# Four plain groups instead of eight in every gate/up stage, and a norm's factor moved to GpSimd

**Profile.** How to read it: one execution, slowest core, us unless ns; L and a number is a source line. 1 busy time by engine, 2 the same in 40 slices (tenths; PEclk the granted TensorE clock), 3 DMA queues, 4 the chain that set the end, 5 groups by cost and what they waited for, 6 DMA issues and landing times.

```text
span 2084.5 us, 38407 instructions
## 1 busy us (share of the span) xinstructions
PE 2054.6 (99%) x16054; PEld 1969.0 (94%) x16054; DVE 1316.8 (63%) x1878; ACT 971.3 (47%) x1643; POOL 147.5 (7%) x121
## 2 busy tenths in 40 slices
PE   8999999999999999999999999999999999999998
PEld 7999999998999999999999999999998788999886
DVE  5998621667585498985128898521763449898523
ACT  5465522436535545655224565522453454555412
POOL 0200000100051220000002000000000022000000
PEclk9999999999999999999999999999999999999999
DMA  4333433331110223324322333421332123333332
GB/s 121 109 102 102 117 98 90 77 82 52 50 32 2 62 79 114 102 82 139 97 58 72 102 109 95 139 84 53 93 86 64 51 62 88 105 107 97 119 99 77
DMA packets 329041, 180.63 MB, mean 87 GB/s; under 512 B 15849, under 2 KB 323344, under 8 KB 328878
## 3 DMA queue, kind: packets, MB, share of 16 engines
q1 hardware_dynamic: 327520, 175.30, 29.2%
q0 software_dynamic: 1024, 2.86, 0.6%
q10 hardware_dynamic: 334, 0.14, 0.0%
HBM read 176.16 MB, written 2.12 MB: 86 GB/s over the span
## 4 chain that ended last, share of the span: by engine, by line
PE 95%; DVE 3%; ACT 1%; issue 1%; DMA 1%; POOL 0%; SPq 0%; DVEq 0%; ACTq 0%
PE psum L701 39%; PE psum L1251 27%; PE psum L713 13%; PE psum L927 6%; PE psum L3075 1%; PE psum L3134 1%; DVE w_hl L565 1%; PE psum L3633 1%; PE psum L2536 1%; DMA stage<-ffn_w_gate 1%; PE psum L3649 0%; PE psum L3644 0%; PE psum L2548 0%; DVE rinv L1825 0%; PE psum L804 0%
## 5 line engine op out<-in xcount | busy, mean ns | idle before, releaser
L701 PE MATMUL psum<-x_hl,w_hl 128*128 128x264 f32 (+1 forms) x4080 | 550.9, 295 | 7.6 <-DVE w_hl L565 4.0
L701 PEld LDWEIGHTS psum<-x_hl,w_hl 128*128 128x128 f32 x4080 | 521.4, 189 | 30.0 <-DVE w_hl L565 9.3
L565 DVE TENSOR_TENSOR w_hl<-stage,w_hl 128x1024 fp32r<-128x1024 f32 (+1 forms) x198 | 275.6, 1392 | 374.9 <-ACT w_hl L558 374.9
L1251 PE MATMUL psum<-seven_x,w_hl 128*128 128x264 f32 (+1 forms) x2688 | 340.7, 282 | 0.0
L558 ACT ACTIVATE w_hl<-stage 128x1024 fp32r<-128x1024 f32 (+1 forms) x198 | 222.2, 1125 | 250.0 <-PE psum L701 99.0
L1251 PEld LDWEIGHTS psum<-seven_x,w_hl 128*128 128x128 f32 x2688 | 330.3, 188 | 0.0
L701 PE MATMUL psum<-acts,w_hl 128*128 128x264 f32 x2376 | 288.9, 284 | 0.0
L701 PEld LDWEIGHTS psum<-acts,w_hl 128*128 128x128 f32 x2376 | 288.6, 188 | 0.0
L1251 PE MATMUL psum<-x_hl,w_hl 128*128 128x264 f32 (+1 forms) x2016 | 262.2, 283 | 0.0
L1251 PEld LDWEIGHTS psum<-x_hl,w_hl 128*128 128x128 f32 x2016 | 251.3, 188 | 0.0
L713 PE MATMUL psum<-x_hl,w_hl 128*128 128x264 f32 (+1 forms) x1728 | 219.2, 286 | 0.7 <-DVE w_hl L565 0.5
(11 more groups left out here) (398 smaller groups left out, 2167.7 us busy)
## 6 DMA issues: line engine op xcount, KB each, us to landing
stage<-ffn_w_down SPq DMA_DIRECT2D x48, 704.0 KB, 4.6
stage<-ffn_w_gate SPq DMA_DIRECT2D x60, 512.0 KB, 3.8
stage<-ffn_w_up SPq DMA_DIRECT2D x60, 512.0 KB, 3.8
spare_stage<-ffn_w_gate SPq DMA_DIRECT2D x28, 512.0 KB, 3.8
spare_stage<-ffn_w_up SPq DMA_DIRECT2D x28, 512.0 KB, 3.8
stage<-odd_w_in SPq DMA_DIRECT2D x24, 512.0 KB, 3.9
stage<-ffn_w_down SPq DMA_DIRECT2D x22, 512.0 KB, 3.5
stage<-even_w_in SPq DMA_DIRECT2D x18, 512.0 KB, 3.9
```

The source lines that it names most:

```text
L565: dve.tensor_tensor(weights(core.w_hl[:, slot.ring, 1, :], *kind), weights(core.stage[:, slot.stage, :], *kind), weights(core.w_hl[:, slot ...
L701: op = pe.matmul(out, lhs, moving[:, moved, kt, t0:t0 + n], start=first and part + moved == 0, stop=last and part == 1)
L1251: op = pe.matmul(k.psum[:, bank, 0:w], k.w_hl[:, slot.ring, side, at:at + P], moving(moved, kt), start=start and kt + side + moved == 0, s ...
```

**Timings so far.**

| | before |
|---|---|
| median of three runs | 2084.97 us |
| profiled execution | 2086.23 us, span 2084.5 us |
| TensorE busy (PE) | 2054.6 us, 99% |
| VectorE busy (DVE) | 1316.8 us, 63% |
| ScalarE busy (ACT) | 971.3 us, 47% |
| GpSimd busy (POOL) | 147.5 us, 7% |
| granted TensorE clock, mean | 0.999 |
| share of PE in the chain that ended last | 95% |

**Task.**

```python
def swiglu(x, w_gate, w_up, w_down):        # 1024 -> 2816 -> 1024
    return (jax.nn.silu(x @ w_gate) * (x @ w_up)) @ w_down

f = swiglu(rms_norm(h, nw[0]), ffn_w_gate[layer, 0], ffn_w_up[layer, 0], ffn_w_down[layer, 0])
h = h + 0.5 * rms_norm(f, nw[1])
```

**Change tried.** A stage now has four plain groups (0 to 3), and 4 to 21 have seven products: 18 in place of 14. ScalarE copies the results of the four plain groups out of PSUM without `rinv`. During the later groups GpSimd multiplies `rinv` into gate and up, ScalarE applies silu, and GpSimd multiplies the two: three GpSimd operations of 128 x 528 for each plain group. GpSimd's two sums of quarters go to VectorE. All orders of work in the first four groups are written out anew. One quarter of x is no longer split, and its place serves as a second pair of weight stages. The tiles 5 and up of the activations are split at the end of group 21 and in the first slots of the down projection; before, 6 and up were split in groups 20 and 21. The core of the diff:

```diff
-SEVEN_FROM, SEVEN = 6, 14
-EARLY_KEPT = 6
+SEVEN_FROM = 4
+SEVEN = FT - SEVEN_FROM
+EARLY_KEPT, FREED_FIRST, KEEP_TILE = 5, 8, 5
...
-QUARTERS = 8
+QUARTERS = 7
...
-        self.x_hl = sb("x_hl", [P, 2, DT, TOK], F32R)
...
+        self.x_hl = sb("x_hl", [P, DT, 2, TOK], F32R)[:].rearrange("p k m t -> p m k t")
...
+        self.x_raw = self.at("x_raw", [P, DT, 2, TOK], self.x_at)[:, 0:DT // 2].rearrange("p k m t -> p (k m) t")
...
+        self.gates_raw = self.at("gates_raw", [P, SEVEN_TILE, TOK], self.arena)
...
-    if is_seven(n) and (n - SEVEN_FROM) % 2 == 0:
-        return core.spare[:, side, :]
-    return core.stage[:, slot.stage, 0:DT * P]
+    if n > SEVEN_FROM and (n - SEVEN_FROM) % 2 == 0:
+        return core.x_raw[:, :, TOK - (2 - side) * P:TOK - (1 - side) * P]
+    flat = core.spare[:, side, :] if n == SEVEN_FROM else core.stage[:, slot.stage, 0:DT * P]
...
-        if n < SEVEN_FROM:
-            pe.wait_ge(k.scaled, phase.evac0 + 2 * (n - 1))
-        else:
-            pe.wait_ge(k.act_full, phase.a0 + n - 1)
-            pe.wait_ge(k.x_lo, phase.x0 + QUARTERS)
+        pe.wait_ge(k.scaled, phase.evac0 + 2 * n - 3 + side)
...
+def banks_read(core, engine, phase, n):
+
+
+    if n < SEVEN_FROM + 2:
+        engine.wait_ge(core.scaled, phase.evac0 + 2 * (n - 1))
+    else:
+        engine.wait_ge(core.act_full, phase.seven0 + n - SEVEN_FROM - 1)
...
-    act.wait_ge(k.act_full, phase.a0 + t + 1)
+    if t < SEVEN_FROM:
+        act.wait_ge(k.x_summed, sums_before(phase) + SUMS + 3 * t + 3)
+    else:
+        act.wait_ge(k.act_full, phase.seven0 + t - SEVEN_FROM + 1)
     if t >= EARLY_KEPT:
-        act.wait_ge(k.slot_used, group_slots(phase, SEVEN_FROM + SEVEN - 1)[-1].count())
+        act.wait_ge(k.slot_used, group_slots(phase, FT - 1)[1 if t < FREED_FIRST else 3].count())
+        act.wait_ge(k.act_full, phase.seven0 + SEVEN - 1)
...
+def head_kept(core, act, phase, s):
+
+
+    k = core
+    n, r = s // 2, s % 2
+    slot = group_slots(phase, n)[r]
+    tile = k.acts_raw[:, n, :] if r else k.gates_raw[:, n, :]
+    act.wait_ge(k.slot_used, slot.count())
+    act.activation(token_cols(tile, phase.cols), bank_cols(k, slot.pair, phase.cols), ACT.Copy).then_inc(k.scaled, 1)
+
+
+def head_silu(core, act, phase, n):
+
+
+    k = core
+    act.wait_ge(k.x_summed, sums_before(phase) + SUMS + 3 * n + 1)
+    cols = token_cols(k.gates_raw[:, n, :], phase.cols)
+    act.activation(cols, cols, ACT.Silu).then_inc(k.gate_silu, 1)
...
+def scalar_head(core, act, phase):
+
+
+    k = core
+    groups_ahead_hi(k, act, phase, 4 - AHEAD)
+    head_kept(k, act, phase, 0)
+    head_kept(k, act, phase, 1)
+    weighted_tiles(k, act, phase)
+    head_kept(k, act, phase, 2)
+    head_kept(k, act, phase, 3)
+    load_table(k, act, ACT.Silu)
+    for s in (5, 6, 7):
+        groups_ahead_hi(k, act, phase, s - AHEAD)
+    x_high(k, act, phase, S_M7)
+    head_kept(k, act, phase, 4)
+    groups_ahead_hi(k, act, phase, 8 - AHEAD)
+    for q in (S_M6, S_M5, S_M3):
+        x_high(k, act, phase, q)
+    head_kept(k, act, phase, 5)
+    x_high(k, act, phase, 4 + A11)
+    x_high(k, act, phase, 4 + A12)
+    groups_ahead_hi(k, act, phase, 9 - AHEAD)
+    head_kept(k, act, phase, 6)
+    groups_ahead_hi(k, act, phase, 10 - AHEAD)
+    x_high(k, act, phase, 4 + A22)
+    head_kept(k, act, phase, 7)
...
+    scalar_head(k, act, phase)
+    for n in range(SEVEN_FROM, FT):
+        ends = n == FT - 1
         for r, slot in enumerate(group_slots(phase, n)):
-            s = slot.local
-            kept_first = is_seven(n) and (r == 2 or r == 1 and not is_seven(n + 1))
+            kept_first = r == 2 or ends and r
...
+            if ends and r == 2:
+                for t in range(EARLY_KEPT, FREED_FIRST):
+                    act_high(k, act, phase, t)
+            if ends and r == 3:
+                for t in range(FREED_FIRST, FT):
+                    act_high(k, act, phase, t)
+            groups_ahead_hi(k, act, phase, slot.local)
+            if not kept_first:
+                seven_kept(k, act, phase, n, r)
+            if r == 3 and 0 < n - SEVEN_FROM <= SEVEN_FROM:
+                head_silu(k, act, phase, n - SEVEN_FROM - 1)
+            if r == 3 and early_tile(n) is not None:
+                act_high(k, act, phase, early_tile(n))
...
+    groups_ahead_lo(k, dve, phase, 4 - AHEAD)
...
+    scaled_tiles(k, dve, phase)
+    quarter_sums(k, dve, phase, S_M7)
+    for s in (5, 6, 7):
+        groups_ahead_lo(k, dve, phase, s - AHEAD)
+    for which in (S_M5, S_M6, S_M3):
+        quarter_sums(k, dve, phase, which)
+    groups_ahead_lo(k, dve, phase, 8 - AHEAD)
+    weight_sums(k, dve, phase, SEVEN_FROM)
+    x_low(k, dve, phase, 4 + A11)
+    x_low(k, dve, phase, 4 + A12)
+    x_low(k, dve, phase, S_M6)
+    groups_ahead_lo(k, dve, phase, 9 - AHEAD)
+    x_low(k, dve, phase, S_M7)
+    groups_ahead_lo(k, dve, phase, 10 - AHEAD)
+    x_low(k, dve, phase, S_M5)
+    x_low(k, dve, phase, 4 + A22)
...
+    vector_head(k, dve, phase)
+    for n in range(SEVEN_FROM, FT):
+        for r in range(RING):
+            seven_outputs(k, dve, phase, n, r)
+            if n == SEVEN_FROM and r == 0:
+                x_low(k, dve, phase, S_M3)
+            if r == 1 and early_tile(n - 1) is not None:
+                act_low(k, dve, phase, early_tile(n - 1))
+            if n == FT - 1 and r == 2:
+                for t in range(EARLY_KEPT, FREED_FIRST):
+                    act_low(k, dve, phase, t)
 
...
+        if ends:
+            for t in range(FREED_FIRST, FH):
+                act_low(k, dve, phase, t)
+            groups_ahead_lo(k, dve, phase, s - 1)
+            for t in range(FH, FT):
+                act_low(k, dve, phase, t)
...
-    quarter_sums(core, pool, phase, S_M7)
-    quarter_sums(core, pool, phase, S_M3)
+    base = sums_before(phase) + SUMS
+    rinv = token_cols(k.rinv[:, :], phase.cols)
+    for n in range(SEVEN_FROM):
+        gate, up = token_cols(k.gates_raw[:, n, :], phase.cols), token_cols(k.acts_raw[:, n, :], phase.cols)
+        pool.wait_ge(k.act_full, phase.seven0 + n + 1)
+        pool.wait_ge(k.scaled, phase.evac0 + 2 * n + 2)
+        pool.wait_ge(k.x_summed, base + 3 * n)
+        pool.tensor_tensor(gate, gate, rinv, ALU.mult).then_inc(k.x_summed, 1)
+        pool.tensor_tensor(up, up, rinv, ALU.mult).then_inc(k.x_summed, 1)
+        pool.wait_ge(k.x_summed, base + 3 * n + 2)
+        pool.wait_ge(k.gate_silu, silu_count(phase, n))
+        pool.tensor_tensor(up, up, gate, ALU.mult).then_inc(k.x_summed, 1)
```

More of the change, by code:

```diff
@@ L367, in __init__ @@
         self.psum = ctx.enter_context(nc.psum_tensor("psum", [P, 8, 512], F32))
-        self.f_down = self.at("f_down", [P, DT, TOK], self.x_at)
+        self.x_raw = self.at("x_raw", [P, DT, 2, TOK], self.x_at)[:, 0:DT // 2].rearrange("p k m t -> p (k m) t")
+        self.f_down = self.at("f_down", [P, DT, TOK], self.x_at + 4 * DT * TOK)
         self.f_mix = self.at("f_mix", [P, DT, TOK], self.arena)
@@ L607, in group_slots, with strips @@
     return [Slot(phase, s // RING, s % RING) for s in range(first, first + (RING if is_seven(n) else 2))]
+def strips(flat):
+    return flat.rearrange("p (a n) -> p a n", n=P)
 def group_stage(core, n, side, slot):
-    if is_seven(n) and (n - SEVEN_FROM) % 2 == 0:
-        return core.spare[:, side, :]
-    return core.stage[:, slot.stage, 0:DT * P]
+    if n > SEVEN_FROM and (n - SEVEN_FROM) % 2 == 0:
+        return core.x_raw[:, :, TOK - (2 - side) * P:TOK - (1 - side) * P]
+    flat = core.spare[:, side, :] if n == SEVEN_FROM else core.stage[:, slot.stage, 0:DT * P]
+    return strips(flat)
 def stage_left(phase, n, side):
@@ L652, in load_groups @@
             src = w[:, n * P:(n + 1) * P].rearrange("(k p) n -> p k n", p=P)
-            sp.dma_start(weights(group_stage(core, n, side, slot), DT, P), src)\
+            sp.dma_start(group_stage(core, n, side, slot), src)\
                 .then_inc(core.w_landed[slot.stage], 16)
@@ L939, in tensor_rows @@
     slots = [Slot(phase, s // RING, s % RING) for s in range(FT)]
-    pe.wait_ge(k.act_full, phase.a0 - 1)
+    pe.wait_ge(k.act_full, phase.seven0 - 1)
     for kt in range(RING):
@@ L946, in tensor_rows @@
         if kt == 0:
-            pe.wait_ge(k.act_full, phase.a0)
+            pe.wait_ge(k.act_full, phase.seven0)
             turned_residual(k, pe, 0)
@@ L1051, in step @@
                 if isinstance(i, int) and i == 0:
-                    pe.wait_ge(k.act_full, phase.a0 - 1 + u // 2)
+                    pe.wait_ge(k.act_full, phase.seven0 - 1 + u // 2)
                 else:
@@ L1190, in plain_by_halves @@
                 op.then_inc(k.product_made, 1)
[L1193 to L1198, removed]
+S_M6, S_M7, S_M5, S_M3 = range(4)
+A11, A12, A22 = range(3)
+A_PLACES = ((0, 0), (DT // 2, 0), (DT // 2, 1))
+SUM_ORDER = (S_M7, S_M5, S_M6, S_M3)
+HIGH_ORDER = (S_M7, S_M6, S_M5, S_M3, 4 + A11, 4 + A12, 4 + A22)
+X_ORDER = (4 + A11, 4 + A12, S_M6, S_M7, S_M5, 4 + A22, S_M3)
```

(131 more changed lines are left out.)

11 lines of the change are left out of this document (removed).

**Predicted.** TensorE was taken to bound the kernel where the change acts: 2084.97 us less 23.4 for 192 matmuls gives 2061.6, plus 8 us of waiting about 2069. Predicted 2068 us, range 2057 to 2083.

**After the run.** New time over old: 1.0059, so slower.

The changed kernel takes 2098.55 us (median of four runs, 2096.55 to 2100.87); the kernel before, run beside it, 2085.18 us. The ratio is 1.0059, 95% interval 1.0046 to 1.0071: 13.4 us slower, where 2068 us was forecast.

A forecast was written before the change was run, and what follows sets the result against it.

The forecast's parts named there:

- Four more seven-product groups save 12 matmuls each, 23.4 us in all: Four more such groups in each of four stages: 192 matmuls off TensorE's path, 2084.97 becomes 2061.6 us if nothing else waits.
- GpSimd holds up VectorE, by 10 us a stage: Beside groups 5 to 9: 12 GpSimd operations a stage, 20 us, half of that lost to VectorE.
- Spare time and a lead of three weight slots give back 7 to 8 us of the 10: VectorE's spare time gives back some 5 us a stage, the lead 2 to 3, leaving about 2 us of TensorE waiting.
- the spare tenth: VectorE's unused time in the seven-product stretch, busy 9.95 of 11 us: some 5 us back over five groups.
- At the end of a stage little waiting: After group 21, 17 activation tiles left to split; ScalarE 0.56, VectorE 0.64 us each, down projection uses one every 0.73 us.
- the forecast's 8 us of waiting: TensorE waiting on delayed VectorE, about 2 us in each stage, 8 us in all, raising 2061.6 to about 2069 us.

**Why the prediction was wrong.**

The kernel was forecast 17 us faster and became 13.4 us slower. The main cause is what twelve GpSimd multiplications a stage do to VectorE: in groups 6 to 9 they draw out VectorE's operations with two inputs in SBUF, and those groups took up to 11.7 us where undisturbed ones take 10.2, 20.7 us over the four stages. With these operations cut to 8 of 528 columns, and all else kept, the kernel took 2078.4 us, 20.2 less than the 2098.55 of the change.

- *Four more seven-product groups save 12 matmuls each, 23.4 us in all.* Right: undisturbed groups are 10.2 us, plain ones 11.7. Another 3.1 us, TensorE's waits for the first plain results, went away too and had not been counted.
- *GpSimd holds up VectorE, by 10 us a stage.* The mechanism was right, and the size near: a group with 5.8 us of GpSimd lost 2.3 us of VectorE, and with GpSimd's operations cut to 8 columns VectorE was busy some 9 us less a stage. Such operations put into the kernel before, on a tile that nothing reads, made it 10.6 us slower, 8.7 us of it in the groups beside them.
- *Spare time and a lead of three weight slots give back 7 to 8 us of the 10.* This step failed. Only the spare tenth was there, some 5 us; groups 6 to 9 lost 5.0 to 5.6 us a stage where 2 were forecast. In the kernel before, with the operations added, the first two groups beside GpSimd kept nearly 10.2 us and a stage lost 1.9 to 2.9 us, which I read as the lead at work. The changed kernel seems to have none: VectorE is busy 10.55 of 10.68 us already in group 4 of the second stage, where GpSimd does nothing. The lead itself was not varied in any run.
- *Nothing was put down for the start of the seven-product stretch.* Groups 4 and 5 are longer by 6.3 us in sum, and stay so with GpSimd's operations cut to 8 columns: TensorE's wait in group 5 of the second stage is 1.84 us in both. VectorE has the sums and low parts of the quarters to finish, two sums of them GpSimd's before, in four plain groups instead of six. That this work is the reason was read from the traces and not tried by itself.
- *At the end of a stage little waiting.* Right for the three down projections, which start without a gap: they use a weight slot for eleven tiles. Wrong for the last stage, whose projection takes a new slot with each tile: its third and fourth slots stood behind 14 tile splits on ScalarE (7.4 us) and 11 on VectorE (6.7 us), and that start took 18.9 us instead of 11.8. With the later tiles split after those slots on both engines it took 13.8 us, and the kernel 2094.7 us.
- *The new layout of x was given no cost.* Alone in the kernel before it cost 4.3 us (2090.45 us where the kernel before beside it took 2086.19; ratio 1.0020, 1.0011 to 1.0030). How much it costs the changed kernel is not shown.

Of the forecast's 8 us of waiting there were 20.7 + 6.3 + 7.1 = 34.1 us: 2085.2 - 23.4 - 3.1 + 34.1 = 2092.8 us, where 2098.55 were measured. Of what is left the changed kernel's trace shows some 2 us as groups of 10.21 us in place of 10.17, and some 3 us as two stretches of 3.4 us in which TensorE's granted clock was 0.50 and the kernel before had 1.00. Why the clock fell there, and whether it has to do with the change, stays open.

**What to carry to other kernels.**

An idle GpSimd is no free engine beside a VectorE that is nine tenths busy with operations of two SBUF inputs: charge VectorE with a part of GpSimd's busy time, here some 0.4, and ask whether its spare time in that very stretch covers it. A lead over the bound engine counts only if the stretch before leaves it standing; when a change also squeezes the stretch before, take the lead as zero. Work that loses its cover at a stage's end must be held against the first needs of each kind of stage that follows, not of the commonest one. And a small rest of an account is held against the granted clock before it is put down to a cause.

**What the runs showed of the hardware.**

A VectorE operation with two inputs in SBUF that starts beside a running GpSimd operation stands still until that one ends: the 48 of them in the changed kernel's groups ended their usual 0.41 to 1.22 us, less some 0.13, after the GpSimd operation's end.

TensorE's rate differed a little with the place and the layout of x_hl, which holds the high and low parts of x. With the kernel's old layout a group of 84 matmuls on 264 columns took 10.17 us, with the parts side by side 10.25 in the old kernel and 10.21 in the changed one, all at a granted clock of 1.00; and in the run that only added GpSimd's tile, which moves x_hl by 2112 bytes, 10.21. The stage's first group kept 10.17 in the run with the new layout, and groups on 256 columns 9.93. No run here shows the mechanism.

After the 4.7 us in which TensorE stood still at the last projection its granted clock was 0.58 over the next 3.4 us and 0.91 over the 3 us behind, so part of that time at the lower level of 1.2 GHz; before the wait it was 1.00. There the wait cost more than itself. With GpSimd's operations cut to 8 columns the same wait was followed by 6.8 us at 0.50. But the clock also fell to 0.50 for 3.4 us at 529.7 and 563.8 us in the changed kernel, where TensorE had been busy without a gap for 4 us before. The two other traces with GpSimd operations of full width show the same two stretches, the three without such operations none there; one trace of each does not show a cause. And a wait of 1.84 us in group 5 of the second stage was followed by 3.4 us at 0.50 with the operations cut to 8 columns, and by 1.00 in the changed kernel.
